# Two tiles normed ahead of the token mixing, and six PSUM banks for the first tile's projections

**Profiler page.** One profiled execution on the slowest core, in us unless ns is written; L12 is line 12 of the kernel. 1 busy time (PEld: TensorE's weight loads), 2 busy tenths in 40 slices (PEclk: granted clock), 3 DMA queues, 4 the chain that ended last, 5 costly groups with the idle time before them and its releaser, 6 DMA issues.

```text
span 2937.5 us, 46553 instructions; the slowest of 8 cores (2921.5 to 2937.5 us)
## 1 busy us (share of the span) xinstructions
PE 2669.4 (91%) x16692; PEld 1406.5 (48%) x16976; DVE 847.8 (29%) x1511; ACT 820.4 (28%) x1316; POOL 388.8 (13%) x572
## 2 busy tenths in 40 slices
PE   3799999997888699999999999999977879999997
PEld 1455555553444355555555555555534444444444
DVE  1221321213555412132123222222135553122123
ACT  3311321113454611131123112211135553122121
POOL 2111001002322211101100000000023221000000
PEclk9899999998999899999999999999989999999999
DMA  9476266352000165544644341344520004535462
GB/s 215 71 103 107 51 99 103 72 103 48 8 12 6 26 114 96 98 82 87 117 77 72 63 80 32 70 70 73 103 48 12 10 1 72 87 56 84 76 122 94
DMA packets 75691, 214.43 MB, mean 73 GB/s; under 512 B 9168, under 2 KB 17104, under 8 KB 74960
## 3 DMA queue, kind: packets, MB, share of 16 engines
q0 software_dynamic: 60896, 187.33, 38.2%
q1 hardware_dynamic: 14576, 24.12, 2.7%
HBM read 390.32 MB, written 8.39 MB: 136 GB/s over the span
## 4 chain that ended last, share of the span: by engine, by line
PE 83%; issue 4%; DMA 4%; ACT 4%; DVE 3%; POOL 1%; DVEq 0%; ACTq 0%; POOLq 0%; SPq 0%
PE ps L125 73%; PE ps L123 10%; DMA arena<-wab 2%; ACT arena L762 2%; ACT arena L469 1%; DMA arena<-wmod 1%; DMA outT<-arena 1%; DVE arena L465 1%; DVE arena L664 1%; POOL arena L424 0%; POOL arena L143 0%; DVE arena L899 0%; DVE arena L514 0%; DVE arena L789 0%; ACT arena L662 0%
## 5 line engine op out<-in xcount | busy, mean ns | idle before, releaser
L125 PE MATMUL ps<-arena 128*128 128x512 bf16 (+8 forms) x14581 | 2515.2, 317 | 207.6 <-ACT arena L762 45.3
L125 PEld LDWEIGHTS ps<-arena 128*128 128x128 bf16 (+1 forms) x14829 | 1243.0, 99 | 1300.0 <-issue 284.2
L123 PE MATMUL ps<-arena 128*128 128x512 bf16 (+6 forms) x2111 | 657.7, 335 | 50.8 <-ACT arena L421 26.8
L562 DVE TENSOR_TENSOR arena<-arena,ps 128x512 bf16<-128x512 f32 (+2 forms) x484 | 291.7, 603 | 1183.5 <-PE ps L123 1131.5
L560 ACT ACTIVATE arena<-ps 128x512 f32<-128x512 f32 (+2 forms) x484 | 256.2, 529 | 1182.1 <-PE ps L123 1177.0
L514 DVE SCALAR_TENSOR_TENSOR arena<-ps,arena 128x512 f32<-128x512 f32 (+3 forms) x296 | 176.8, 608 | 580.8 <-PE ps L123 580.6
L123 PEld LDWEIGHTS ps<-arena 128*128 128x128 bf16 (+1 forms) x2147 | 207.2, 99 | 221.2 <-issue 85.4
L469 ACT ACTIVATE arena<-arena 128x512 bf16<-128x512 f32 (+3 forms) x296 | 201.5, 707 | 256.0 <-DVE arena L465 251.3
L143 POOL DMA_DIRECT2D arena<-wab x176 | 93.9, 537 | 643.8 <-PE ps L123 642.2
L762 ACT ACTIVATE arena<-ps 128x1024 bf16<-128x1024 f32 x167 | 161.9, 1027 | 53.1 <-PE ps L123 48.8
L465 DVE TENSOR_TENSOR arena<-arena 128x512 f32<-128x512 f32 (+3 forms) x256 | 156.0, 633 | 32.3 <-ACT arena L469 16.1
(11 more groups left out here) (30 smaller groups left out, 175.5 us busy)
## 6 DMA issues: line engine op xcount, KB each, us to landing
arena<-wab POOLq DMA_DIRECT2D x176, 512.0 KB, 6.7
arena<-wo POOLq DMA_DIRECT2D x64, 704.0 KB, 7.5
arena<-wmod POOLq DMA_DIRECT2D x144, 256.0 KB, 6.3
outT<-arena SPq DMA_DIRECT2D x24, 256.0 KB, 2.1
arena<-xT SPq DMA_DIRECT2D x8, 640.0 KB, 17.4
arena<-xT SPq DMA_DIRECT2D x16, 256.0 KB, 12.4
arena<-wout POOLq DMA_DIRECT2D x4, 1024.0 KB, 11.9
arena<-win POOLq DMA_DIRECT2D x2, 1536.0 KB, 13.3
```

The lines of the kernel that those rows point to most:

```text
L123: self.ops["pe"].append(lambda e, l=l, r=r, o_i=o_i, st_i=st_i, sp_i=sp_i: e.matmul(o_i, l, r, start=st_i, stop=sp_i, skip_group_check=sha ...
L125: self.ops["pe"].append(lambda e, l=l, r=r, o_i=o_i, st_i=st_i, sp_i=sp_i: e.matmul(o_i, l, r, start=st_i, stop=sp_i, skip_group_check=sha ...
L562: S.op("dve", lambda e: e.tensor_tensor(gTb[:, j, off:off + n], sa_s[pi][:, 0:n], pb[pi][:, 0:n], ALU.mult), reads=[("sa", pi), BK[2 + pi] ...
```

**Timings so far.**

| | before |
|---|---|
| median of 3 runs | 2958.87 us (2958.42 to 3239.11) |
| the profiled execution's own time | 2939.05 us |
| span of its slowest core | 2937.5 us (cores 2921.5 to 2937.5) |
| mean granted clock of the cores | 0.973 to 0.976 |
| TensorE matmuls busy | 2669.4 us, 91% |
| VectorE, ScalarE, GpSimd busy | 847.8, 820.4, 388.8 us |
| share of TensorE in the chain that ended last | 83% |
| loads of input weights (`wab`) | 176, 512 KB each, 6.7 us from issue to landing |

**Task.**

```python
for l in range(2):                     # h: latent (4, 4096, 1024), hc: context (4, 256, 1024)
    h = h + 0.5 * mx[:, 2] * swiglu(norm_modulate(h, norm_ffn1[l], mx[:, 0], mx[:, 1]), w_ffn1_in[l], w_ffn1_out[l])
    n = norm_modulate(h, norm_mix[l], mx[:, 3], mx[:, 4])       # rmsnorm over 1024, scale, shift
    u, q, k, v = split(n @ w_in[l])                            # 512, 512, 128, 128 columns
    q, k = apply_rope(q), apply_rope(k)
    attn = latent_attention(q, k, v, kc, vc, sink)             # windowed, blocks of 128, and the context
    pool = einsum(pool_windows(u) - u, w_pool[l]) * pool_scale[l]
    h = h + mx[:, 5] * (concatenate([pool, attn]) @ w_out[l])
    h = h + 0.5 * mx[:, 8] * swiglu(norm_modulate(h, norm_ffn2[l], mx[:, 6], mx[:, 7]), w_ffn2_in[l], w_ffn2_out[l])
# the context stream goes the same way; output: rmsnorm(h, norm_final)
```

**Modification.** The norms of tiles 0 and 1 are both issued in the output pass before the mixing, one behind the other. Tile 0 goes into a new view, `nTt0`, over the memory of `pooled` and `aot`, which move from behind `qT` to the place behind `wkvu`; `wq` and what follows it move up by 8 KB, and `cm` goes ahead of `band`. At tile 0 no norm is issued any more, and its projections, the fold and its pooling products take PSUM banks 6, 7, 0, 1, 2, 3 in turn in place of 6 and 7. The norms of tiles 2 to 4 stay where they were.

```diff
@@ -299,10 +299,15 @@
         pos[0] = PH2
         nTt = parts(BF16, [8, 512], "nTt")
         wkvu = alloc(BF16, [8, WKV], dma=True, key=("wkvu",))
+        pooled = parts(BF16, [4, 512], "pooled")
+        aot = parts(BF16, [4, 512], "aot")
+        nTt0 = A.view(pos[0] - 8192, BF16, [8, 512])
+        for k in range(8):
+            S.place(("nTt0", k), pos[0] - 8192 + 1024 * k, 1024)
         wq = alloc(BF16, [8, 512], dma=True, key=("wq",))
         cst = [alloc(F32, [512], dma=True, key=("cs", i)) for i in range(2)]
+        cm = alloc(BF16, [512], dma=True, key=("cm",))
         band = alloc(BF16, [16, BW], dma=True, key=("band",))
-        cm = alloc(BF16, [512], dma=True, key=("cm",))
         ident, perm, mprev, mnext = (cm[:, 128 * i:128 * (i + 1)] for i in range(4))
         psc = alloc(F32, [4], key=("psc",))
         esb = alloc(F32, [8], key=("esb",))
@@ -311,8 +316,6 @@
         Vaug = parts(BF16, [5, 4 * 2 * VW], "Vaug").rearrange("p t (b g d) -> p (t b) g d", b=4, g=2)
         utok = parts(BF16, [NRING, 512], "utok")
         qT = [parts(BF16, [4, 512], "qT", i) for i in range(3)]
-        pooled = parts(BF16, [4, 512], "pooled")
-        aot = parts(BF16, [4, 512], "aot")
         otok = [alloc(BF16, [512], dma=True, key=("otok", i)) for i in range(2)]
         qsb = [alloc(BF16, [512], dma=True, key=("qsb", i)) for i in range(2)]
         rt = [alloc(F32, [512], dma=True, key=("rt", i)) for i in range(2)]
@@ -619,16 +622,18 @@
                     lambda: S.dma("pool", None, band, bandT, writes=[("band",)])]
 
         def mix_norm(l, t):
+
             curp["par"] = l % 2
             n = min(512, (19 if l == DEPTH - 1 else 20) * 128 - t * 512)
-            return norm_steps(512 * t, n, 1, lambda k, o2, m: nTt[:, k, o2:o2 + m], lambda k: [("nTt", k)], eng="dve", bank=6 if t == 0 else 4,
-                              sq="act" if t == 0 else "pool", ahead=t > 0)
+            return norm_steps(512 * t, n, 1, lambda k, o2, m: nTt[:, k, o2:o2 + m], lambda k: [("nTt", k)], bank=4, sq="pool", ahead=True)
 
         def mix_tail(l, nmain):
+
             curp["par"] = l % 2
-            norm = norm_steps(0, 512, 1, lambda k, o2, m: nTt[:, k, o2:o2 + m], lambda k: [("nTt", k)], early=True)
+            norms = [norm_steps(0, 512, 1, lambda k, o2, m: nTt0[:, k, o2:o2 + m], lambda k: [("nTt0", k)], early=True),
+                     norm_steps(512, 512, 1, lambda k, o2, m: nTt[:, k, o2:o2 + m], lambda k: [("nTt", k)], early=True)]
             ld = mix_loads(l)
-            return norm_chain([norm]), {nmain // 8: [ld[0]], 3 * nmain // 8: [ld[1]], 5 * nmain // 8: ld[2:]}
+            return norm_chain(norms), {nmain // 8: [ld[0]], 3 * nmain // 8: [ld[1]], 5 * nmain // 8: ld[2:]}
 
         def mix(l, tail):
             last = (l == DEPTH - 1)
@@ -673,8 +678,6 @@
                         S.mm(p, [(wplT[:, g, :], wpo[:, g, 512 * hf:512 * (hf + 1)])], reads=[("wplT",), ("wpo",)], writes=[pk])
                         evac(wf[:, g, 512 * hf:512 * (hf + 1)], p, [pk], [("wf",)])
 
-            nk = [("nTt", k) for k in range(8)]
-
             def rope(src, sk, n, o, dst, dkey):
                 dcos, dsin = cst[0][:, o:o + n], cst[1][:, o:o + n]
                 qi = take("qs", 2)
@@ -697,6 +700,8 @@
                 b0 = c0 // 128
                 steps = []
                 hold = {}
+                nTc, nname = (nTt, "nTt") if t else (nTt0, "nTt0")
+                nk = [(nname, k) for k in range(8)]
 
                 def cs_load():
                     S.dma("sp", None, cst[0][:, 0:n], cosT[:, c0:c0 + n], writes=[("cs", 0)])
@@ -705,21 +710,21 @@
                 def k_step():
                     cs_load()
                     p, pk = proj()
-                    S.mm(p[:, 0:n], [(wkvu[:, k, 512:640], nTt[:, k, 0:n]) for k in range(8)], reads=[("wkvu",)] + nk, writes=[pk])
+                    S.mm(p[:, 0:n], [(wkvu[:, k, 512:640], nTc[:, k, 0:n]) for k in range(8)], reads=[("wkvu",)] + nk, writes=[pk])
                     hold["k"] = rope(p, pk, n, 0, kT[:, c0:c0 + n], ("kT", t))
 
                 def v_step():
                     p, pk = proj()
                     pairs = []
                     for tb in range(nb):
-                        pairs += [(nTt[:, k, tb * 128:(tb + 1) * 128], wkvu[:, k, 640:768], p[:, tb * 128:(tb + 1) * 128], k == 0, k == 7) for k in range(8)]
+                        pairs += [(nTc[:, k, tb * 128:(tb + 1) * 128], wkvu[:, k, 640:768], p[:, tb * 128:(tb + 1) * 128], k == 0, k == 7) for k in range(8)]
                     S.mm(p, pairs, reads=[("wkvu",)] + nk, writes=[pk])
                     S.op("act", lambda e: e.copy(Vaug[:, b0:b0 + nb, :, 0:64], p[:, 0:n].rearrange("p (b g d) -> p b g d", b=nb, g=2)),
                          reads=[pk], writes=[("Vaug", t)])
 
                 def u_step(tb):
                     p, pk = proj()
-                    S.mm(p, [(nTt[:, k, tb * 128:(tb + 1) * 128], wkvu[:, k, 0:512]) for k in range(8)], reads=[("wkvu",)] + nk, writes=[pk])
+                    S.mm(p, [(nTc[:, k, tb * 128:(tb + 1) * 128], wkvu[:, k, 0:512]) for k in range(8)], reads=[("wkvu",)] + nk, writes=[pk])
                     i = (b0 + tb) % NRING
                     evac(utok[:, i, :], p, [pk], [("utok", i)])
 
@@ -728,7 +733,7 @@
 
                 def q_step(c):
                     p, pk = proj()
-                    S.mm(p[:, 0:qn], [(wq[:, k, c * 128:(c + 1) * 128], nTt[:, k, qo:qo + qn]) for k in range(8)], reads=[("wq",)] + nk, writes=[pk])
+                    S.mm(p[:, 0:qn], [(wq[:, k, c * 128:(c + 1) * 128], nTc[:, k, qo:qo + qn]) for k in range(8)], reads=[("wq",)] + nk, writes=[pk])
                     hold[c] = rope(p, pk, qn, qo, qT[t % 3][:, c, qo:qo + qn], ("qT", t % 3, c))
 
                 ub = [tb for tb in range(nb) if b0 + tb >= qlo]
@@ -861,7 +866,9 @@
                     side = side[cut:]
                 else:
                     ast = a_steps(t)
-                    if t + 1 < 5:
+                    if t == 0:
+                        pbank["l"] = [6, 7, 0, 1, 2, 3]
+                    elif t + 1 < 5:
                         sqs, side = mix_norm(l, t + 1)
                         for i, f in enumerate(sqs):
                             ast.insert(2 + 2 * i, f)
@@ -871,7 +878,7 @@
                 busy_act[0] = 0
                 if prev:
                     pbank["l"] = ([7] if t == 5 else [6, 7]) + [0, 1, 2, 3]
-                    if t + 1 < 5:
+                    if 0 < t < 4:
                         rest = side[9:]
                         cuts = [side[:6], side[6:9]] + [rest[i * len(rest) // 4:(i + 1) * len(rest) // 4] for i in range(4)]
                     else:
```

**Outcome.** Faster: a run takes 0.66% less time than it did.

| | before | after |
|---|---|---|
| median on the device, 20 executions each | 2958.43 us | 2939.38 us |
| time against before | 1 | 0.9934, 95% interval 0.9905 to 0.9963 |
| profiled execution, span of the slowest core | 2937.5 us | 2938.0 us |
| cores 0 to 3 in it, median | 2930.7 us | 2909.9 us |
| VectorE, ScalarE, GpSimd busy | 847.8, 820.4, 388.8 us | 847.7, 828.0, 373.4 us |

Some executions of each kernel are in a slower state, in which the cores of a die are granted a lower clock: the first row is over all 20, while every ratio in this document is of the fast executions alone, whose medians are 2938.9 us before and 2918.0 after, and the times of the experiments belong beside these two.

The account below looks back on a forecast made before the run. The prediction took TensorE to bound the kernel: about 17 us saved per layer, 34 in all, less 14 given back at the feed-forward stages, net 20, from 2958.9 to about 2938 us, range 2920 to 2952.

Parts of the forecast that it names:

- The saving in front of tile 1: Between tile 0 and tile 1, moving tile 1's norm under the output pass saves about 15 us per layer, leaving about 9.5.
- the six banks: In tile 0, four waits for one of two banks mostly go, saving 2.5 us per layer.
- Its division: Split of the per-layer saving: about 15 us from moving tile 1's norm, 2.5 from bank waits, about 1 before tile 0.
- The step that failed: Between tile 0 and tile 1, the eight fold products stay, at about 0.43 us each.
- the slower case: Tile 1's norm doesn't end within the output pass and its 10 us stay before tile 1: about 2969 us.
- first waits: The wait before tile 0 mostly goes, saving about 1 us per layer.
- The room in the output pass: VectorE and ScalarE have room under the output pass for tile 1's norm.
- The sums that moved there: The sums of tile 1's norm cost 1.7 us per layer in the output pass.
- What is given back: At the next feed-forward stage, the first weight load waits for the last mixing product: 7 us per layer, 14 in all.
- The clock: At the start of the feed-forward stage, a lowered clock costs perhaps 1 us per layer.

**Why the prediction was right.**

The prediction was 2938 us, 20 below the kernel before; the kernel took 2939.38, 19 below it, 0.9934 of before (0.9905 to 0.9963). The main cause is the norm of the second tile: it no longer stands on TensorE's path between the projections of tile 0 and tile 1, and that is worth 9.3 us in each of the two layers. With that norm alone put back, the kernel took 0.9994 of before, and a wait of 9.30 us ahead of tile 1 came back.

**The saving in front of tile 1, right in sum.** Expected were 15 us per layer from the norm and 2.5 from the six banks; the stretch from the start of tile 0 to the start of tile 1 fell from 47.5 to 29.4 us in the first layer and from 39.5 to 22.4 in the second, by 18.1 and 17.1 us. The waits for the norm, 9.29 and 9.57 us before on core 0, are not in the trace any more. What stays between the last projection product of tile 0 and tile 1 was put at 9.5 us; on core 0 it is 10.7 in the first layer, where it was 24.9.

**Its division, wrong.** The norm was given 15 us per layer and the six banks 2.5. Undone one at a time, the norm is worth 9.3 us in each layer (put back alone: 38.7 and 31.7 us) and the banks 6.9 and 6.3 (two banks in the changed kernel: 36.3 and 28.7 us). Together that is 16.2 and 15.6 us; of the other 1.9 and 1.5, 0.6 and 0.4 go with the new places (46.9 and 39.1 us with these alone), and the rest is saved by either change alone, so that undoing one of them does not bring it back. The step that failed concerns the fold, the eight products that multiply the pooling weights into the output weights: it was counted at eight times 0.43 us whatever the banks, so its shortening went to the norm. On two banks each pair of fold products waited for evacuations, which took 0.58 us on ScalarE and 0.69 on VectorE, and the eight lasted 6.3 us; on six banks they took 2.7 to 3.6 in one piece. That the sum came out is in this part luck: the norm was priced too high and the banks too low, and both were changed at once. For the same reason the slower case, in which the norm stays in front of tile 1, was too dark. It was priced at 10 us more than the kernel before, with 7 us saved by banks and first waits in both layers together. The kernel with the norm put back took 0.9994 of before (0.9964 to 1.0024), and in it the stretch was 8.8 and 7.8 us shorter than before.

**The room in the output pass, right.** Sixteen more squares on ScalarE (192 against 176) and the multiplications of VectorE fit; tile 0 started without a wait in both layers on every core, where it had waited 0.6 and 1.8 us on most of them (about 1 was expected). The sums that moved there were priced at 1.7 us per layer and cost 1.6: from the first product of the output pass for its narrow tile of columns to its last product it took 87.6 and 78.4 us before and 89.1 and 79.9 after. With these two terms the saving per layer is 17.1 and 17.3 us, where about 17 was expected.

**What is given back, right in kind and size.** The pooled and attention outputs, read by the very last mixing product, were put where the next stage's first two weight blocks are loaded. Expected were 7 us per layer, 6 of a longer wait and 1 of a lowered clock; the stretch from that product into the feed-forward stage grew by 7.5 and 6.6 us. In the first layer 5.5 of them are wait and 2.0 slower products. Two runs show that the places did it. With the new places alone in the kernel before, the time rose to 1.0038 (1.0022 to 1.0054), and the wait in front of the feed-forward stage of the first layer went from 1.98 us to between 6.1 and 8.1. When the changed kernel loads its first two blocks into the memory of q's projection weights instead, one line, the wait there is 1.98 again and the time 2904.06 us, 0.9884 (0.9865 to 0.9904). So the change left about two fifths of its gross gain lying: 14.1 of 35.2 us.

**The clock, half right.** A lowered clock was expected in front of the feed-forward stage and is there: after a wait of 6.45 us the granted clock behind it was 0.50, the lower of the two levels, and the first six product groups took 1.6 to 2.9 us longer than the 8.65 us before. The Trainium skill, "TensorE: Matmul & The Clock Gate", section "HAM oscillation — how this bites in real kernels", describes a kernel in which the wait for a transfer between two groups of products let the clock fall, so that each next group started at the low clock. The trace agrees: from the first product of the stage to the ninth it took 3.36 us, 1.72 before. For the first products of tile 1 the prediction had no term. On core 0 the first seven still took 3.15 us, as before: the fold behind a wait of 4.24 and the short pooling products ran at 0.59, and the clock was 0.50 when tile 1 began. On three of the eight cores in the first layer, and on one in the second, tile 1 began at the full clock. The stretch hardly shows the difference (29.1 to 29.5 us over the cores).

**Left open.** The mixing of the first layer from tile 1 to its last product took 274.8 to 282.4 us before (median 275.1) and 273.8 to 281.8 after (median 277.9 on cores 0 to 5). It was near 277.6 in the other kernels with the second normed tile and at 274.6 in the one with the new places alone. The cause of these 3 us stays open; they were in no term of the prediction.

**What to carry to other kernels.**

When buffers change places, list what is loaded over them next and which instruction reads them last: here a memory swap that looked neutral made the first load of the next stage wait for the last product of this one, 7 us per layer, and starting that stage with the other two buffers of its ring won it back. When a serial piece of work is moved off the path, ask whether what remains there (here a fold on two banks) has a limit of its own, and price each part by undoing it alone, since parts that are changed together hide each other's share.

**What was not expected of the hardware.**

The clock was often still low in front of tile 1 when its long wait had gone. On core 0 a wait of 4.24 us, 2.69 us of fold and four short groups of pooling products with waits of up to 0.9 between them gave a granted clock of 0.59, then 0.50 at the start of tile 1; other cores of the same execution began tile 1 at 1.00. A load that is sent at the last moment also cost more than the wait that it made: the wait itself (4.5 us more on core 0 in the first layer) and then about 2 us of products at the low clock behind it.

The time between the tiles did not follow the clock either. The fold took 2.7 to 3.6 us over the cores and the stretch was the same to 0.4 us. On core 0 ScalarE and VectorE emptied the banks in turn, a pair every 1.47 us (VectorE's starts were 708.02, 709.48, 710.95 and 712.42), and tile 1 began behind a wait of 0.94 us for ScalarE. That these evacuations set the pace there was not tried by a run of its own.
